# A two-layer hybrid decoder: the norm's factor applied at the drains of both feed-forward layers

## What was changed

Both feed-forward layers now use the form that `ffn1` had. `hhi` and `hlo` of blocks 0 and 1 are made inside the phase before (mixer or glu), without the meeting at its end for the engines. The first gate and up tiles run on blocks 0 and 1, then the squares' sums, then block 2 with the totals between. In `ffn0` the PSUM banks that turn are six; banks 4 and 5 hold the norm's sums and then the tables' scratch, which lay in `n_r` (now the norm's factor, kept through the layer).

```diff
@@ blocks 0 and 1 in the phase before: mixer, ScalarE and VectorE
+            a.ahead("ffn0")
+            for n in range(2):
+                for kt in range(KT):
+                    a.after_old("DVE", f"{e}.x{kt}.{n}")
+                    high(a, 1, n, kt)
+            a.back()
...
             for n in (1, 2):
                 for m in range(KT):
                     add_x(e, m, n)
+                    v.ahead("ffn0")
+                    lower(v, 1, n - 1, m)
+                    v.back()
@@ the same in glu
+                    if m == KT - 1 and n < 2:
+                        a.ahead("ffn1")
+                        for kt in range(KT):
+                            a.after_old("DVE", f"x{kt}.{n}")
+                            high(a, 3, n, kt)
+                        a.back()
...
+                    if m == KT - 1:
+                        add_gated(m, n)
+                        if n < 2:
+                            v.ahead("ffn1")
+                            for kt in range(KT):
+                                lower(v, 3, n, kt)
+                            v.back()
@@ the head of a layer on TensorE
+                if ph == "ffn0":
+                    turning = [b for b in left if b not in SCRATCH]
+                    take = rotation(p, turning, {b: left_drains[b] for b in turning})
...
+                at = [wait_weights(p, u) for u in first]
...
+                raw_block(0, 0)
+                raw_block(1, 0)
+                raw_block(0, 1)
+                raw_block(1, 1)
+                raw_sums(p, norm_bank)
+                raw_total(p, 0, norm_bank)
+                raw_block(0, 2)
+                raw_total(p, 1, norm_bank)
+                raw_block(1, 2)
+                raw_total(p, 2, norm_bank)
@@ the drains of ffn0
-                        if f and not late:
+                        if 0 < f < SR + 2:
                             aside(11000 if f == 1 else 9300)
-                        for j in range(2) if late else ():
+                        for j in range(2):
                             for n in range(NC3):
                                 rated(sg, "tg", "g", f, j, n)
...
-                                v.go(V.tensor_tensor(ab[:, j, blk(n)], ps[:, v.bank(f"ab{f}.{j}.{n}"), 0:NB], sg[:, j, blk(n)], ALU.mult), f"ab{f}.{j}.{n}")
@@ the tables' scratch
-        t1 = n_r[:, 0:PQ * 9 * G16].rearrange("p (q k c) -> p q k c", q=PQ, k=9)
+        QH = PQ // 2
+        t1 = [ps[:, b, 0:QH * 9 * G16].rearrange("p (q k c) -> p q k c", q=QH, k=9) for b in SCRATCH]
+        ta = ps[:, SCRATCH[0], 0:PQ * G16].rearrange("p (q c) -> p q c", q=PQ)
+        t8 = ps[:, SCRATCH[0], 0:PQ * P].rearrange("p (q c k) -> p q c k", q=PQ, k=STEP)
+        a_ = ps[:, SCRATCH[1], 0:PQ * (NBLK // 2)].rearrange("p (q n) -> p q n", q=PQ)
@@ the meeting
-                    E.meet()
+                    if who == "POOL" or ph not in ("mix", "glu"):
+                        E.meet()
```

More of the change, by code:

```diff
@@ L118, in __init__, with ahead, back, after_old @@
                 self.who, self.e = who, eng
-                self.n, self.seen, self.pfx, self.i = 0, {}, "", 0
+                self.n, self.seen, self.pfx, self.i, self.old = 0, {}, "", 0, ""
             def begin(self, phase, i):
-                self.i, self.pfx = i, f"{phase}{i}."
+                self.i, self.old, self.pfx = i, self.pfx, f"{phase}{i}."
+            def ahead(self, phase):
+                self.old, self.pfx = self.pfx, f"{phase}0."
+            def back(self):
+                self.pfx = self.old
+            def after_old(self, who, name):
+                value = plan.get((who, self.old + name))
+                if value is None:
+                    plan["missing"].add((who, self.old + name))
+                    value = 1
+                self.until(who, value)
             def go(self, ins, *names):
@@ L168, in meet, with meet_old @@
                     value = plan.get((who, self.pfx + "end"), 0)
+                    if value:
+                        self.until(who, value)
+            def meet_old(self):
+                for who in sems:
+                    value = plan.get((who, self.old + "end"), 0)
                     if value:
@@ L372, in raw_total, with high, lower @@
             p.go(nc.tensor.matmul(ps[:, b, 0:NB], part[z, :], ring(nh, RING - 1)[z], start=True, stop=True), f"st{n}")
+        def high(a, gi, n, kt):
+            a.go(nc.scalar.activation(hhi[:, kt, blk(n)], x[:, kt, blk(n)], AF.Copy, scale=gains[:, gi, kt:kt + 1]), f"hi{n}.{kt}")
+        def lower(v, gi, n, kt):
+            v.after("ACT", f"hi{n}.{kt}")
+            v.go(nc.vector.scalar_tensor_tensor(hlo[:, kt, blk(n)], x[:, kt, blk(n)], gains[:, gi, kt:kt + 1], hhi[:, kt, blk(n)].bitcast(F32), ALU.mult, ALU.subtract), f"lo{n}.{kt}")
         def raw_square(e, n, kt):
@@ L381, in raw_square, with raw_act @@
                 e.go(nc.vector.tensor_tensor(slot12(k), x[:, kt, blk(n)], x[:, kt, blk(n)], ALU.mult), f"sq{n}.{kt}")
-        def raw_act(a, gi):
+        def raw_act(a, ph, gi):
             nc.scalar.preload_act_table_set(LOGEXP)
[L386 to L390, removed]
+            a.meet_old()
             for n in range(NC3):
@@ L393, in raw_act @@
                     raw_square(a, n, kt)
-            high(2)
+            for kt in range(KT):
+                high(a, gi, 2, kt)
             a.after("PE", f"ss{NC3 - 1}.{KT - 1}")
@@ L402, in raw_dve @@
         def raw_dve(v, gi):
[L403 to L410, removed]
+            v.meet_old()
             for n in range(NC3):
@@ L413, in raw_dve @@
                     raw_square(v, n, kt)
-            low(2)
+            for kt in range(KT):
+                lower(v, gi, 2, kt)
         eps_t = sb("eps_t", [P, 4])
@@ L658, in piece_at @@
             return k % KT, k // KT
+        left, left_drains = [], {}
+        SCRATCH = (4, 5)
         def mix_pe(p):
@@ L924, in mix_pe @@
                     out_piece(e, m, n, take)
+            left[:] = [DENSE[(dense + k) % 7] for k in range(7)]
+            left_drains.update(held)
         def mix_act(a):
@@ L1389, in mix_dve, with rotation @@
                     add_x(e, m, n)
-        def rotation(p):
+                    v.ahead("ffn0")
+                    lower(v, 1, n - 1, m)
+                    v.back()
+        def rotation(p, order=tuple(range(8)), drains=None):
             held = [None] * 8
+            drains = dict(drains or {})
             turn = 0
@@ L1399, in take @@
                 nonlocal turn
-                b = turn % 8
+                b = order[turn % len(order)]
+                if b in drains:
+                    p.after_old(*drains.pop(b))
                 if held[b] is not None:
@@ L1410, in body @@
             def body(p):
[L1411 to L1436, removed]
-                else:
-                    sums(p, 0, take)
-                    sums(p, 1, take)
@@ L1441, in block_ready, with norm_bank @@
[L1441 to L1444, removed]
+                first = [unit(ph, 0, u) for u in range(2)]
+                if ph == "ffn0":
+                    turning = [b for b in left if b not in SCRATCH]
+                    take = rotation(p, turning, {b: left_drains[b] for b in turning})
+                    def norm_bank(who, name):
+                        if name == "ln2":
+                            p.after("ACT", "ln0")
+                        plan[("bank", p.pfx + name)] = SCRATCH[name in ("ln0", "ln2")]
+                        return SCRATCH[name in ("ln0", "ln2")]
+                else:
+                    take = norm_bank = rotation(p, (6, 7, 0, 1, 2, 3, 4, 5), {6: ("ACT", "sig6.1"), 7: ("ACT", "sig6.2"), **{n: ("DVE", f"ab7.{n}") for n in range(3)}, **{3 + n: ("ACT", f"sig7.{n}") for n in range(3)}})
@@ new lines, in body, with raw_block @@
+                at = [wait_weights(p, u) for u in first]
+                def raw_block(j, n):
+                    s = at[j]
+                    out = ps[:, take("DVE", f"{('tg', 'ub')[j]}0.0.{n}"), 0:NB]
+                    for kt in range(KT):
+                        p.after("DVE", f"lo{n}.{kt}")
+                        w_h = whi[:, s, kt * P:(kt + 1) * P]
+                        w_l = wlo[:, s, kt * P:(kt + 1) * P]
+                        for q, (w, r) in enumerate(((w_h, hhi), (w_h, hlo), (w_l, hhi))):
+                            ins = nc.tensor.matmul(out, w, r[:, kt, blk(n)], start=kt == 0 and q == 0, stop=kt == KT - 1 and q == 2)
+                    p.go(ins, f"{('g', 'u')[j]}0.0.{n}")
+                    plan[("PE", f"unit{first[j]}")] = p.n
@@ L1445, in body @@
+                raw_block(0, 0)
[8 more added lines that the diff above has]
+                raw_total(p, 2, norm_bank)
                 for f in range(NF + 1):
                     if f < NF:
-                        if f == 0 and not late:
```

(51 more changed lines are left out.)

## The program it belongs to

```python
def rmsnorm(x, g):
    xf = x.astype(jnp.float32)
    y = xf * lax.rsqrt(jnp.mean(xf * xf, axis=-1, keepdims=True) + EPS) * g.astype(jnp.float32)
    return y.astype(x.dtype)

def swiglu(h, w_in, w_out):
    gu = h @ w_in
    return (jax.nn.silu(gu[..., :FFN_HIDDEN]) * gu[..., FFN_HIDDEN:]) @ w_out
...
        x = x + out
        x = x + swiglu(rmsnorm(x, norm_ffn_g[i]), w_ffn_in[i], w_ffn_out[i]).astype(x.dtype)
```

## Baseline

| | |
|---|---|
| median of 3 runs (lowest to highest) | 3339.38 us (3334.08 to 3341.84) |
| profiled execution, its time | 3344.76 us |
| its span, mean granted TensorE clock | 3343.0 us, 0.964 |
| PE busy | 3157.8 us (94%) |
| DVE busy | 1959.9 us (59%) |
| ACT busy | 813.2 us (24%) |
| POOL busy | 853.0 us (26%) |
| chain that ended last | PE 87%, DVE 9%, ACT 1%, issue 1%, POOL 1%, DMA 1% |

### Its profile

One profiled execution on the slowest core, in us unless ns is written; L12 is line 12 of the kernel. 1 busy time (PEld: TensorE's weight loads), 2 busy tenths in 40 slices (PEclk: granted clock), 3 DMA queues, 4 the chain that ended last, 5 costly groups with the idle time before them and its releaser, 6 DMA issues.

```text
span 3343.0 us, 69153 instructions
## 1 busy us (share of the span) xinstructions
PE 3157.8 (94%) x29901; PEld 2972.2 (89%) x29901; DVE 1959.9 (59%) x4351; ACT 813.2 (24%) x1842; POOL 853.0 (26%) x762
## 2 busy tenths in 40 slices
PE   5999999999999999889999999978898999999998
PEld 4879898988888888789999999966897999999997
DVE  5556666666666666678777777369223443444345
ACT  3334343444434343320100111123102100000001
POOL 2202121212112121123333323333232333333331
PEclk7979999999999999999999999988899999999999
DMA  3111212121111121101222222257221111111111
GB/s 99 47 59 48 71 55 73 53 67 62 64 60 60 60 66 53 47 26 53 66 86 73 72 86 73 72 203 238 61 49 32 45 51 45 45 51 45 45 51 64
DMA packets 110431, 223.46 MB, mean 67 GB/s; under 512 B 23984, under 2 KB 58288, under 8 KB 109104
## 3 DMA queue, kind: packets, MB, share of 16 engines
q1 hardware_dynamic: 81504, 177.65, 17.0%
q10 hardware_dynamic: 28624, 41.38, 3.9%
HBM read 177.86 MB, written 41.14 MB: 66 GB/s over the span
## 4 chain that ended last, share of the span: by engine, by line
PE 87%; DVE 9%; ACT 1%; issue 1%; POOL 1%; DMA 1%; SPq 0%; POOLq 0%; DVEq 0%; ACTq 0%
PE ps L224 34%; PE ps L695 16%; PE ps L1464 15%; PE ps L781 5%; PE ps L729 2%; PE ps L756 1%; PE ps L722 1%; PE ps L707 1%; PE ps L749 1%; PE ps L762 1%; PE ps L769 1%; PE ps L713 1%; PE ps L1425 1%; PE ps L240 1%; DVE x L1248 1%
## 5 line engine op out<-in xcount | busy, mean ns | idle before, releaser
L224 PE MATMUL ps<-hhi,whi 128*128 128x344 f32 x2376 | 763.3, 321 | 6.0 <-DVE hlo L348 3.5
L224 PE MATMUL ps<-hhi,wlo 128*128 128x344 f32 x2376 | 760.4, 320 | 0.0
L224 PE MATMUL ps<-hlo,whi 128*128 128x344 f32 x2376 | 759.6, 320 | 0.0
L2345 POOL TENSOR_TENSOR wtick<-wtick 128x1 f32<-128x1 f32 x213 | 51.4, 241 | 2346.6 <-PE ps L224 791.4
L2348 POOL TENSOR_TENSOR wlo<-wraw,whi 128x1024 fp32r<-128x1024 f32 x213 | 532.5, 2500 | 17.1
L224 PEld LDWEIGHTS ps<-hhi,whi 128*128 128x128 f32 x2376 | 448.2, 189 | 9.1 <-DVE hlo L348 3.7
L224 PEld LDWEIGHTS ps<-hhi,wlo 128*128 128x128 f32 x2376 | 447.9, 188 | 0.0
L224 PEld LDWEIGHTS ps<-hlo,whi 128*128 128x128 f32 x2376 | 447.4, 188 | 0.1
L695 PE MATMUL ps<-hhi,whi 128*128 128x344 f32 x1152 | 385.6, 335 | 1.8 <-DVE tg L1121 1.8
L695 PE MATMUL ps<-hhi,wlo 128*128 128x344 f32 x1152 | 369.5, 321 | 0.0
L695 PE MATMUL ps<-hlo,whi 128*128 128x344 f32 x1152 | 369.0, 320 | 0.0
(11 more groups left out here) (425 smaller groups left out, 4954.0 us busy)
## 6 DMA issues: line engine op xcount, KB each, us to landing
wraw<-in_w SPq DMA_DIRECT2D x213, 512.0 KB, 3.5
dwork<-keep_rows SPq DMA_DIRECT2D x64, 256.0 KB, 3.7
S<-in_sin ACTq DMA_DIRECT2D x16, 512.0 KB, 3.9
drw<-keep_del SPq DMA_DIRECT2D x32, 256.0 KB, 3.4
out_sout<-S ACTq DMA_DIRECT2D x16, 512.0 KB, 2.7
keep_u<-hraw SPq DMA_DIRECT2D x8, 580.0 KB, 4.4
uu<-keep_u SPq DMA_DIRECT2D x8, 580.0 KB, 5.8
keep_tab<-cp ACTq DMA_DIRECT2D x8, 576.0 KB, 5.4
```

What stands on the lines that cost most here:

```text
L224: ins = nc.tensor.matmul(out, w, r[:, kt, blk(n)], start=k == 0, stop=k == 3 * KT - 1)
L2345: G.tensor_tensor(wtick[:, 1:2], wtick[:, 0:1], wtick[:, 0:1], ALU.add)
```

## A guess before measuring

TensorE was taken to bound the kernel, busy 94% of the span. The heads gain 19 us, the opening loses 7 and the rounds about 4: 8 us faster, 3331 us, range 3320 to 3345.

## Timing with the edit

The kernel now needs 1.3% more time.

The changed kernel takes 3378.44 us (3377.16 to 3380.92, 4 runs), the kernel before 3336.73 us (3329.59 to 3341.84, 4 runs). The ratio is 1.0127 with a 95% interval of 1.0106 to 1.0149: slower by about 42 us. Ratios here compare undisturbed runs alone, so they can differ a little from the quotient of two medians. The profiled execution took 3377.84 us with a span of 3376.0 us.

What follows compares the result with a forecast made beforehand.

Steps and rivals of the forecast that it cites:

- The heads: Starts of both feed-forward layers: gain 14 us in the first and 5 us in the second, 19 together.
- GpSimd's split of the second weight tile: Head of the first layer: first blocks still wait for this split, ending 3.9 us after the mixer's last piece.
- the four first blocks: Head of the first layer: four blocks take 18.1 us, as the second layer's head shows.
- A steady round: First layer's rounds: VectorE has room, busy 51.6 of 70.9 us; 0 to 1 us may leak each round.
- The work ahead of the drains: First layer's rounds: side work ahead of VectorE's drains, named within the leak of 0 to 1 us a round.
- The opening: First layer's opening stretch: VectorE busy 61.3 of 68.3 us, about 9 more come; TensorE waits some 7 us.
- The other side: First layer: VectorE's queue delays gate drains 2 to 3 us in eight rounds, 10 in opening; 3350 us; slower 0.16.

## Review

### Why the prediction was wrong

Predicted were 3331 us, 8 us faster than before; measured was 3378.4 us, 42 us slower (ratio 1.0127, 1.0106 to 1.0149). The direction was wrong. **The main cause is where VectorE's new gate drains stand in its queue: behind 16.3 us of table work, while TensorE has only six PSUM banks to run ahead into.** With part of that table work moved behind the drains, and nothing else altered, the kernel took 1.0007 times the time of before (0.9985 to 1.0030) instead of 1.0127, and in the traces the layer's rounds, 37 us longer than before with the change, came down by 36.

- *The heads.* The prediction gave 14 us of gain to the stretch between the mixer and the first ordinary projection, and 5 us to its like in the second layer. Measured: 57.2 to 44.4 us and 50.1 to 45.0 us, 18 us in all. This part held, with its terms: the first blocks waited for GpSimd's split of the second weight tile (4.2 us in the first head, 3.9 forecast), and the four first blocks took 17.5 us, forecast from the other layer as 18.1.
- *A steady round.* This is the step that failed. The prediction argued that a round has room, since VectorE was busy for 51.6 of 70.9 us, and let 0 to 1 us leak. Each of seven rounds lost about 5 us: 3.4 us of wait and about 1.7 us of matmuls at the lower clock level behind it. The room was there, as forecast (57.2 us of VectorE work in a 76 us round, a quarter idle), but at the wrong time. Before the change, ScalarE drained the gates while VectorE did the tables; after it, the gate drains come when the tables' share is done. The test is one of dates, not of totals. Counted from VectorE's first table operation, the first gate drain begins after 16.3 us and takes 0.5, while TensorE stands without a bank after 13.6. Both numbers could be had beforehand: the same block of table operations lasts 16.4 us in the old trace, and three gate blocks of 3.8 us and the table products fill six banks.
- *The work ahead of the drains was named and not priced.* The prediction mentioned side work ahead of the drains within its 0 to 1 us. The program measures this work out in nominal nanoseconds: 9,300 of them read like 9.3 us, and they last 16.3. Small operations of 0.17 us start every 0.20 us, and operations with both inputs in SBUF took longer beside GpSimd's weight splits: one took 2.44 us where one of the same shape took 0.42.
- *The opening*, from the first ordinary projection of the first feed-forward layer to its first output piece. Forecast were 7 us of waits; it grew by 19.1 us (68.1 to 87.2). That VectorE is too full there was right, the size was not: 14.2 us of waits came, and 4.9 us by the clock, which the sum had left out. VectorE's work grew by 13 us (61.3 to 74.5), where 9 were forecast; and the 7 us in which it was not busy before were no room, since its queue waited for no other engine in that stretch. Here the load most likely decides. Moving table work behind the drains gave back only 5 us; with 12 us of table work left out as well, and the pieces ahead of the drains shorter (71.8 to 59.8 us of VectorE in that stretch), the opening took 68.0 us, TensorE busy throughout.
- *The other side.* The prediction's strongest path to a slower kernel was this very one, gate drains 2 to 3 us late in every one of eight rounds and 10 us in the opening, 3350 us. It named the mechanism and stopped short on the size: waits of 3.4 us, each with about 1.7 us of slow clock behind it, in seven rounds, and 19 us in the opening. It got a chance of 0.16, together with every other way to a slower kernel.
- *Rivals.* VectorE's load in a round is excluded: with the order mended it did 58 us of work in rounds of 71.0 us. The six banks are a condition and not a cause by themselves: with a seventh bank and the old order of drains the kernel took 1.0027 times the time of before. Six banks with 12 more VectorE operations a round, but the gates on ScalarE, cost 18 us (1.0054), which was not expected; none of it stood at the place of the gate waits. That kernel also held each up's bank through three operations. What of the 18 us is due to load, to banks and to this was not separated.

With all of the table work placed better, in the opening too, the change comes out even (0.9996, 0.9976 to 1.0016): the heads' 18 us are spent on the opening's 14 and on small losses.

### What to carry to other kernels

When a drain moves to another engine, read on that engine's timeline what its queue does at the time when the drain will be due, and compare that with how long TensorE can run ahead in free banks; that VectorE was idle for a quarter of the round said nothing about it. Split side work into pieces shorter than that lead, and put them behind drains that others wait for. Where an engine is busy for 90% of a stretch, look whether its queue ever waited there: if not, there is no room. Count each gap of a few microseconds on TensorE with the slow stretch that follows it, here 1.7 us behind each 3.4.

### What was unexpected of the hardware

A wait of 3.4 us was enough each time for the granted clock to fall: 0.50 to 0.68 in the 4 us behind it, 14 to 18 matmuls instead of 27. In the opening, behind waits of 8.9 and 5.2 us, it was 0.50 in the first 4 us and 0.90 over the whole 87 us. In the head of `ffn0` a wait of 4.2 us was followed by 15 us at 0.84. Behind a wait of 2.1 us (with the table work split in the opening too) and one of 0.5 us (with a seventh bank) it stayed at 1.00.

A VectorE operation with both inputs in SBUF (L1789 in the changed kernel, 128x256) took 2.44 us beside GpSimd's 2.40 us weight split, where another of that shape (L1792) took 0.42 us 3.4 us later. The Trainium skill, "SBUF — State Buffer", section "Who interferes with whom", says that such an operation contends with a GpSimd instruction that reads SBUF, that the ports they share are an exclusive lock, and that the order of issue decides who blocks. The trace agrees: VectorE's operation began 0.24 us after GpSimd's and ended 0.28 us after it. It also bears on the change: the new product of `ab` and `sg` has both inputs in SBUF, and in a round it averaged 0.98 us, where one beside which GpSimd did nothing took 0.52.
